# Hybrid flow backbone on one core: attention's PSUM banks dealt anew, value products in two bursts, four modulation products moved into the first heads

## The chip, the cores and the metric

The kernel runs on one core of one Trainium2 chip. The metric is the device time in microseconds (us) of the whole program, the median of several executions; the profile is of one more execution. The core has a matrix engine (TensorE, "PE" in the profile, with its weight loads "PEld"), VectorE (DVE), ScalarE (ACT), GpSimd (POOL), and DMA queues of which SyncE (SP) issues most. Each engine runs its own list of instructions in order, and the lists meet at semaphores.

## The reference

One layer of a flow-matching backbone, for 512 latent tokens and 128 context tokens of width 1024. What matters here is its first half:

```python
sh1, sc1, g1, sh2, sc2, g2 = adaln(cvec, lp['w_mod'], lp['b_mod'])   # silu(c) @ w_mod + b, 6 rows of 1024
h = modulate(rms_norm(x, lp['norm1']), sh1, sc1)
z = h @ lp['w_in']
q, k, v, xr, gb = jnp.split(z, ...)          # 8 q heads, 2 kv heads of 64; xr and gb of 512
...                                          # per-head QK norm, rotary positions on the latent tokens
attn = attend(q, k_all, v_all)               # latent: 512 + 128 cached keys; context: 128 keys
xc = dw_conv(xr, lp['conv_w'], lp['conv_b'])
lru, finals = rg_lru(xc, h0, ...)            # gated linear scans in both directions
rec = lru * jax.nn.gelu(gb)
x = x + g1 * (jnp.concatenate([attn, rec], axis=-1) @ lp['w_out'])
```

A mixture of 32 experts follows, which the change does not touch. All is in fp32.

## The kernel before

Everything before the experts is one hand-ordered stream on each engine. The parts that the change and the prediction speak of, in TensorE's order:

- `first_modulation(...)` and `modulation(n)` multiply silu(c) by `w_mod`. The 6 rows of 1024 are three groups of 2048 columns with eight products (chunks of 128 inputs) each: `n` = 8 to 15 is the second group, 16 to 23 the third. One call is four matmuls of 512 columns, each on 32 columns of the array, summed in PSUM bank 0. The products stand in pairs between the others. `mod_rows(g)` on VectorE adds the bias, `mod_out(g)` on ScalarE's queue writes the rows to DRAM, and SyncE reads them back as broadcast rows late in attention (`mod2_in`, L433 and after).
- `z(m, part)` is the input projection for the recurrent half, eight column blocks `m` (0 to 3 are `xr`, 4 to 7 the gate branch `gb`) times two parts (512 latent, 128 context tokens). `gates(u)` are the block-diagonal gate products. `z_evict` on ScalarE empties the banks, for the last two blocks through Gelu.
- `qkv(i, part)` is the projection for 128 tokens, `TILE` = context tile first, then the four latent tiles. After each, `squares` (ScalarE), the sums, `heads(i)` (VectorE, with a power on GpSimd) make the normed and rotated q and k, `turn(i)` on TensorE transposes them, `q_out(i)` (ScalarE) and `rests(i)` (VectorE) put them down in a high and a low half.
- The order of the projections is `z` 0 to 5, `qkv` 0 to 4, `z` 6, `z` 7; `JOBS` lists it and deals banks 1 and 2 in turn. The pairs of the last four modulation products stand behind `qkv(0)` and inside `qkv(1)` and `qkv(2)`. The last `turn`s stand between the parts of `z(6)` and `z(7)`.

The attention loop runs over `n` = head slots, 8 heads for each of 4 latent tiles and then the context tile (N = 40). In slot `n` TensorE issues the scores of head `n` (L1744, banks 0/1 or 2/3 in turn; waits until the exponential of head `n` - 2 has read them), the transposes of the probabilities of head `n` - 3 (L1753, five of 128 x 128, one for each key tile, all in banks 4 and 5; waits until ScalarE has copied out those of head `n` - 4), and a part of the value products (L1771). These are made for four heads at once: five key tiles, two matmuls on 64 columns of the array for each. They start at slot `m` + 4 of the group's last head `m`, two key tiles in the first slot and one in each of the next three, into bank 6 or 7 by turns of the token tile:

```python
for i in ((0, 1), (2,), (3,), (4,))[part]:
```

VectorE in slot `n`: the row maximum of head `n` (L1170), its negative times the scale (L1171), then the reciprocal of the sum and the scaling of head `n` - 1 (L1175, L1176). In slots 4, 8, 12 and 16 it also makes a block of `rec` (L1183). ScalarE in slot `n`: the copy of the transposes of head `n` - 3 (L721, 640 columns), the exponential of head `n` (L726), and once a tile the copy of the value products (L731, `mixT`).

Behind attention come the output projection (L1704), the router and the expert loop. SyncE's list issues the loads in order; each waits for the place it fills. The first expert weights wait for `mix_rec` (the last `rec` block, slot 16), the next for `mixT`, the later ones for stages of the output projection.

## Time and profile before

| | us |
|---|---|
| median of 3 runs | 611.59 (610.48 to 612.98) |
| the profiled execution | 611.45 |
| its span in the trace | 609.6 |
| TensorE busy | 580.8 (95%) |
| VectorE busy | 346.8 (57%) |
| ScalarE busy | 181.7 (30%) |

The span is from the first to the last instruction of the trace. Starts below are in us from the span's start. A matmul's end in the trace is modelled and overlaps the next one, so what a stretch of TensorE costs is read from one start to the next. An fp32 matmul or transpose of two passes is two instructions, so `x8` of the value products is four matmuls.

### The profile page before, as it was taken

Reading aid. Unit: us, or ns where it says so; the run is one execution under the profiler, and the core shown is the slowest. Engines: PE = TensorE matmul, PEld = TensorE weight load, DVE = VectorE, ACT = ScalarE, POOL = GpSimd, SP = SyncE. Lnnn points to the kernel's source line nnn. Section 1 sums busy time; section 2 is a strip of 40 time slices with the busy share of each in tenths; the row PEclk is TensorE's granted clock in tenths of the full one; section 3 lists DMA queues with packets and bytes.
Section 4 is the critical chain, followed back from the end, with each engine's and each line's share of the span. In section 5 each row is a group of like instructions: output and inputs, shape, how many; then the busy total and the mean of one; then the engine's idle time right before and its main releaser. Section 6 shows DMA issues by size and latency. Waiting matters only on the chain.

```text
span 609.6 us, 9311 instructions
## 1 busy us (share of the span) xinstructions
PE 580.8 (95%) x3278; PEld 325.8 (53%) x3279; DVE 346.8 (57%) x788; ACT 181.7 (30%) x379; POOL 109.0 (18%) x130
## 2 busy tenths in 40 slices
PE   4999999999999899999999999999999999989895
PEld 1544555455556676654555555555555555555453
DVE  2754898864464988764766687433433343432337
ACT  4203687811134877741111111111111111111110
POOL 4000011121242100000000011322232223222241
PEclk9989999999999999999999999999999999999999
DMA  8999833540008819809311999999999999999997
GB/s 315 374 371 354 313 142 143 207 171 1 1 27 231 339 51 235 361 11 390 153 69 41 357 380 384 410 417 419 420 417 403 416 418 419 420 417 417 419 409 297
DMA packets 48498, 175.89 MB, mean 289 GB/s; under 512 B 11633, under 2 KB 17789, under 8 KB 35408
## 3 DMA queue, kind: packets, MB, share of 16 engines
q1 hardware_dynamic: 36816, 155.06, 65.0%
q0 software_dynamic: 6688, 15.42, 7.2%
q10 hardware_dynamic: 4960, 4.96, 2.5%
q8 instruction: 21, 0.34, 0.2%
q14 instruction: 13, 0.11, 0.0%
HBM read 163.11 MB, written 21.14 MB: 302 GB/s over the span
## 4 chain that ended last, share of the span: by engine, by line
PE 83%; DMA 8%; SPq 4%; DVE 3%; issue 2%; ACT 0%; DVEq 0%; POOLq 0%; ACTq 0%
PE ps L1926 18%; PE ps L1704 11%; PE ps L1617 11%; PE ps L1949 9%; PE ps L1629 9%; PE ps L1744 4%; PE ps L1771 4%; SPq L385 3%; PE ps L1592 3%; DMA w<-h_rows,slot_token 3%; PE ps L1753 3%; PE ps L1886 3%; PE ps L1538 2%; DMA w<-w_mod 2%; DMA expert_w<-y_rows 2%
## 5 line engine op out<-in xcount | busy, mean ns | idle before, releaser
L1926 PE MATMUL ps<-expert_w,hT_mixT 128*64 128x256 f32 x1120 | 134.0, 388 | 6.0 <-issue 5.9
L1926 PEld LDWEIGHTS ps<-expert_w,hT_mixT 128*64 128x64 f32 x1120 | 84.3, 134 | 58.7 <-issue 15.8
L1617 PE MATMUL ps<-hT_mixT,w 128*128 128x128 f32 (+1 forms) x256 | 74.3, 444 | 1.2 <-DVE hT_mixT L1008 1.2
L1704 PE MATMUL ps<-w,hT_mixT 128*128 128x512 f32 x160 | 71.9, 597 | 0.0
L1949 PE MATMUL ps<-expert_w,hT_mixT 128*64 128x512 f32 x276 | 66.0, 599 | 0.4 <-ACT hT_mixT L808 0.4
L803 ACT ACTIVATE hT_mixT<-ps 128x128 f32<-128x128 f32 x36 | 10.0, 278 | 177.9 <-PE ps L1926 177.9
L1617 PEld LDWEIGHTS ps<-hT_mixT,w 128*128 128x128 f32 x256 | 39.5, 193 | 36.9 <-issue 33.7
L1444 DVE SCALAR_TENSOR_TENSOR w<-ps,hT_mixT,w 128x1024 f32<-128x1024 f32 x17 | 21.8, 1284 | 57.6 <-PE ps L1949 57.4
L1629 PE MATMUL ps<-w_qkv,hT_mixT 128*128 128x512 f32 (+1 forms) x160 | 53.1, 488 | 0.0
L1397 DVE SCALAR_TENSOR_TENSOR hT_mixT<-hT_mixT,ps 128x128 f32<-128x128 f32 x36 | 10.4, 288 | 67.0 <-ACT hT_mixT L803 67.0
L1704 PEld LDWEIGHTS ps<-w,hT_mixT 128*128 128x128 f32 x160 | 29.1, 191 | 29.9 <-issue 29.7
L1629 PEld LDWEIGHTS ps<-w_qkv,hT_mixT 128*128 128x128 f32 x160 | 29.8, 190 | 21.6 <-issue 19.7
L895 POOL DMA_INDIRECT y_rows<-w,slot_row_now x16 | 29.0, 1815 | 47.8 <-DVE w L1444 47.8
L1949 PEld LDWEIGHTS ps<-expert_w,hT_mixT 128*64 128x64 f32 x276 | 19.0, 136 | 31.2 <-issue 28.7
L1170 DVE TENSOR_REDUCE softmax_stat<-ps 128x1 f32<-128x640 f32 (+1 forms) x40 | 28.6, 716 | 10.3 <-PE ps L1744 10.2
L1744 PE MATMUL ps<-k_stack,q_stack 128*128 128x320 f32 (+1 forms) x144 | 30.7, 331 | 3.3 <-ACT q_work L726 3.3
L1744 PEld LDWEIGHTS ps<-k_stack,q_stack 128*128 128x128 f32 x144 | 21.3, 188 | 16.8 <-issue 11.5
L726 ACT ACTIVATE q_work<-ps,softmax_stat 128x640 f32<-128x640 f32 (+1 forms) x40 | 28.3, 708 | 4.4 <-DVE softmax_stat L1171 3.9
L721 ACT ACTIVATE w_qkv<-ps 128x640 f32<-128x640 f32 (+1 forms) x40 | 24.7, 618 | 14.5 <-PE ps L1753 14.2
L880 POOL DMA_INDIRECT w<-h_rows,slot_token_now x17 | 17.8, 1047 | 60.8 <-PE ps L1886 52.4
L1771 PE MATMUL ps<-w_qkv,v_tok 128*64 128x256 f32 x168 | 25.6, 400 | 0.0
L1753 PE MATMUL ps<-ident,q_work 128*128 128x128 f32 x168 | 25.2, 275 | 0.0
(315 smaller groups left out, 762.4 us busy)
## 6 DMA issues: line engine op xcount, KB each, us to landing
expert_w<-exp_w_down SPq DMA_DIRECT2D x30, 1024.0 KB
expert_w<-exp_w_gate SPq DMA_DIRECT2D x27, 1024.0 KB
expert_w<-exp_w_up SPq DMA_DIRECT2D x27, 1024.0 KB
w_mod_ring<-w_mod SPq DMA_DIRECT2D x14, 1024.0 KB, 6.5
y_rows<-zero_rows POOLq DMA_DIRECT2D x10, 512.0 KB, 6.0
expert_w<-y_rows SPq DMA_DIRECT2D x10, 512.0 KB, 11.6
recurrence<-w_mod SPq DMA_DIRECT2D x8, 512.0 KB, 10.2
w<-w_in SPq DMA_DIRECT2D x4, 1024.0 KB, 16.8
```

The lines of the kernel that those rows point to most:

```text
L721: act.activation(probT[:, m % HEADS, 0:k], wide[:, 4 * 512:4 * 512 + k], ACT.Copy).then_inc(S["pT_a"], 1)
L726: act.activation(probs(n), scores(n), ACT.Exp, scale=SCALE, bias=sm[:, 1, n:n + 1], accum_out=sm[:, 2, n:n + 1]).then_inc(S["prob"], 1)
L895: pool.indirect_dma_start(a["y_rows"], bass.IndirectOffsetOnAxis(index, 0), y, None, bounds_check=TOP * TOK - 1, oob_is_err=False).then_in ...
L1170: step(dve.tensor_reduce(sm[:, 0, n:n + 1], scores(n), AXY, ALU.max))
L1617: ins = pe.matmul(ps[:, bank, 0:n], w1v[:, c, m * P:(m + 1) * P], HM[:, c, lo:lo + n], start=(c == 0), stop=(c == DC - 1))
L1629: ins = pe.matmul(ps[:, bank, 0:n], HM[:, c, t * P:(t + 1) * P], wqv[:, c, lo:lo + n], start=(c == 0), stop=(c == DC - 1))
L1704: ins = pe.matmul(ps[:, 2 * (t % 2) + half, :], HM[:, c, t * P:(t + 1) * P], w1v[:, c, half * 512:(half + 1) * 512], start=(c == 0), stop= ...
L1744: ins = pe.matmul(ps[:, bank, 0:k], qs[:, h, t * P:(t + 1) * P], ks[:, g, s, lo:lo + k], start=(s == 0), stop=(s == 1))
L1753: ins = pe.transpose(ps[:, 4 + i // 4, (i % 4) * P:(i % 4 + 1) * P], prob[:, m % 3, i * P:(i + 1) * P], ident[:, :])
L1771: ins = pe.matmul(out.rearrange("p (b n) -> p b n", b=2), vt[:, i if t < LT else NT, g * HD:(g + 1) * HD], probT[:, 4 * g + e:4 * g + 4:2, ...
L1926: ins = pe.matmul(ps[r, 2 + k, 0:2 * P].rearrange("p (k f) -> p k f", k=2), xT[:, c, r], gate_up(i)[:, :, c, k:FF:FC], start=(c == 0), sto ...
L1949: ins = pe.matmul(ps[r, 5 + half, :].rearrange("p (a n) -> p a n", a=4), actT[:, c, r], down(i, c, half), start=(c == 0), stop=(c == FC - 1))
```

## The change

Five things change together.

1. The transposes of a latent head no longer fill banks 4 and 5 together. Four go to bank 4 or 5 by turns of the head; the fifth goes to a quarter of bank 7, which four heads fill. ScalarE copies 512 columns for each head, and after each fourth head the whole of bank 7 in one more copy. TensorE waits for the copy of head `n` - 5 in place of `n` - 4.
2. The value products of four heads come in two bursts, key tiles 0 and 1 in one slot and 2, 3 and 4 two slots later, one slot later than before, and all into bank 6.
3. The last four modulation products (`FILLED`) leave the stretch of the projections. They are issued behind the scores of slots 1, 2, 4 and 5, into bank 6, two of their weight chunks lie in new places (`xr`, `gate_w`), VectorE adds their sum to the rows in slot 6, and SyncE writes those rows out.
4. `z(6)` moves from behind `qkv(4)` to behind `qkv(0)`, into banks 4 and 6, and is copied out raw; one Gelu over three blocks comes later. `z(7)` alone stands behind `qkv(4)`, in quarters around `turn(3)` and `turn(4)`, and its Gelu goes to `hT_mixT`.
5. The scores of slot 0 no longer wait for the copies of `z(7)`; those of slot 1 do.

```diff
-JOBS = [("z", m) for m in range(6)] + [("q", k) for k in range(NT)] + [("z", 6), ("z", 7)]
+JOBS = [("z", m) for m in range(6)] + [("q", 0), ("z", 6)] + [("q", k) for k in range(1, NT)] + [("z", 7)]
+LINE = [job for job in JOBS if job != ("z", 6)]
+BANK = {job: 1 + i % 2 for i, job in enumerate(LINE)}
+FILLED, MODULATED = (1, 2, 4, 5), 6
...
+        def z_bank(m, part):
+
+            if m == 6:
+                return (4, 6)[part]
+            return (BANK["z", m], 6 if m == 1 else 3)[part]
...
-            for n in range(DC + 4, MG * DC):
+            for n in range(DC + 4, MG * DC - 2):
                 modulation_done(n - 2)
                 w_mod(n)
+            sp.wait_ge(S["conv"], 8 * LC)
+            w_mod(MG * DC - 2)
+            sp.wait_ge(S["gate_mm"], 2 * UNITS)
+            w_mod(MG * DC - 1)
             sp.wait_ge(S["z_mm"], 2 * len(JOBS))
...
+            sp.wait_ge(S["mod_ev"], MG + 2)
+            for v in range(2):
+                sp.dma_start(a["mod_rows"][v, (MG - 1) * WIDE:MG * WIDE].rearrange("(q n) -> q n", q=4),
+                             msb[v:v + 97:32, :]).then_inc(S["mod_out"], 16)
             sp.wait_ge(S["mod_out"], 32 * (MG - 1))
...
             squares(0)
+            z_evict(6, (0,))
             cached_k_out()
+            z_evict(6, (1,))
             squares(1)
             q_out(0)
             squares(2)
-            mod_out(2)
             q_out(1)
...
             squares(4)
-            act.wait_ge(S["z_ev"], 4 * (LC - 2) + 4)
-            act.activation(gb[:, 0:2, :], gb[:, 0:2, :], ACT.Gelu_apprx_tanh).then_inc(S["gelu"], 1)
-            z_evict(6, (0,))
+            act.wait_ge(S["z_ev"], 2 * 7)
+            act.activation(gb[:, 0:3, :], gb[:, 0:3, :], ACT.Gelu_apprx_tanh).then_inc(S["gelu"], 1)
             q_out(3)
-            z_evict(6, (1,))
             z_evict(7, (0,))
...
-                    k = KEYS if m < HEADS * LT else CTX
+                    k, bank = (512, 4 + m % 2) if m < HEADS * LT else (CTX, 4 + 3 * (m % 2))
...
-                    act.activation(probT[:, m % HEADS, 0:k], wide[:, 4 * 512:4 * 512 + k], ACT.Copy).then_inc(S["pT_a"], 1)
+                    act.activation(probT[:, m % HEADS, 0:k], ps[:, bank, 0:k], ACT.Copy).then_inc(S["pT_a"], 1)
+                    if m < HEADS * LT and m % 4 == 3:
+                        act.activation(probT[:, m % HEADS - 3:m % HEADS + 1, 512:KEYS],
+                                       ps[:, 7, :].rearrange("p (b n) -> p b n", b=4), ACT.Copy).then_inc(S["pT_a"], 1)
...
+                if n == MODULATED:
+                    dve.wait_ge(S["mod_mm"], 1 + DC // 2 + 2 * DC)
+                    dve.tensor_tensor(msb[:, :], ps[:, 6, :], msb[:, :], ALU.add).then_inc(S["mod_ev"], 1)
...
             qkv(0, 0)
             qkv(0, 1)
-            modulation(DC + 12)
-            modulation(DC + 13)
+            z(6, 0)
+            z(6, 1)
             qkv(1, 0)
...
-            modulation(DC + 14)
-            modulation(DC + 15)
             for i in range(2, NT):
                 qkv(i, 0)
+                if i == 2:
+                    pe.wait_ge(S["z_ev"], 2 * 7)
                 turn(i - 2)
                 qkv(i, 1)
-            for m, i in ((6, 3), (7, 4)):
-                z(m, 0)
-                turn(i)
-                z(m, 1)
+            z(7, 0, fore)
+            turn(3)
+            z(7, 0, aft)
+            z(7, 1, fore)
+            turn(4)
+            z(7, 1, aft)
...
+                if n in FILLED:
+                    modulation(MG * DC - len(FILLED) + FILLED.index(n))
...
-                    if m:
-                        pe.wait_ge(S["pT_a"], m)
-                    for i in range(NT if m < HEADS * LT else 1):
-                        ins = pe.transpose(ps[:, 4 + i // 4, (i % 4) * P:(i % 4 + 1) * P],
-                                           prob[:, m % 3, i * P:(i + 1) * P], ident[:, :])
+                    if m >= 2:
+                        pe.wait_ge(S["pT_a"], turned(m - 2))
+                    if m < HEADS * LT:
+                        if m % 4 == 0 and m:
+                            pe.wait_ge(S["pT_a"], 5 * (m // 4))
+                        for i in range(4):
+                            pe.transpose(ps[:, 4 + m % 2, i * P:(i + 1) * P], prob[:, m % 3, i * P:(i + 1) * P], ident[:, :])
+                        ins = pe.transpose(ps[:, 7, m % 4 * P:(m % 4 + 1) * P], prob[:, m % 3, 512:KEYS], ident[:, :])
...
-                m = (n - 7) // 4 * 4 + 3
-                part = (n - 7) % 4
+                m = (n - 8) // 4 * 4 + 3
+                part = (n - 8) % 4
...
-                        if g == 0 and t >= 2:
-                            pe.wait_ge(S["mixT"], t - 1)
+                        if g == 0 and t >= 1:
+                            pe.wait_ge(S["mixT"], t)
+                    if part == 2 and t < LT:
+                        pe.wait_ge(S["pT_a"], turned(m) + 1)
                     kt = range(NT) if t < LT else range(1)
-                    for i in ((0, 1), (2,), (3,), (4,))[part]:
+                    for i in ((0, 1), (), (2, 3, 4), ())[part]:
```

## Rows read from the trace of the kernel before

**Rows 1.** The page: span, then PE and DMA busy tenths in 40 slices.

```profile
span 609.6 us, 9311 instructions
...
PE   4999999999999899999999999999999999989895
...
DMA  8999833540008819809311999999999999999997
```

**Rows 2.** Busy by stretch: PE, PEld, DVE, ACT, POOL, clock, DMA share, GB/s.

```profile
193.50:206.26 12.76, 9.45 (x62) 7.49 (x62) 11.99 (x30) 10.05 (x20) 2.79 (x3) 1.00 1.00 341
...
230.52:238.60 8.08, 8.08 (x59) 5.69 (x60) 6.41 (x17) 5.92 (x12) 0.00 (x0) 1.00 1.04 240
```

**Rows 3.** Chain that ended last: start, length, line, instructions, among the projections.

```profile
127.56 1.85 PE ps L1538 x16
...
175.13 6.87 PE ps L1617 x16
182.66 8.65 PE ps L1617 x32
```

**Rows 4.** Timeline of ScalarE and VectorE behind the last qkv.

```profile
182.63 0.42 DVE L1112 TENSOR_TENSOR q_rotated<-q_work 128x256 f32<-128x256 f32 x1
...
183.59 1.41 DVE L1139 TENSOR_TENSOR q_stack<-ps,q_stack 64x512 fp32r<-64x512 f32 x2
...
192.00 0.39 ACT L666 ACTIVATE k_stack<-ps 128x256 fp32r<-128x256 f32 x1
...
192.42 0.42 DVE L1129 TENSOR_TENSOR k_stack<-ps,k_stack 128x256 fp32r<-128x256 f32 x1 [7.43 <-ACT k_stack L666]
```

**Rows 5.** Timeline of the first eight head slots.

```profile
193.51 1.46 PE L1744 MATMUL ps<-k_stack,q_stack 128*128 128x320 f32 x8
...
194.38 0.82 DVE L1170 TENSOR_REDUCE softmax_stat<-ps 128x1 f32<-128x640 f32 x1
...
195.43 0.79 ACT L726 ACTIVATE q_work<-ps,softmax_stat 128x640 f32<-128x640 f32 x1
...
202.06 0.82 DVE L1183 TENSOR_TENSOR hT_mixT<-gelu_gb,xc 128x640 f32<-128x640 f32 x1
...
206.19 1.08 PE L1771 MATMUL ps<-w_qkv,v_tok 128*64 128x256 f32 x8
...
207.21 0.85 PE L1744 MATMUL ps<-k_stack,q_stack 128*128 128x320 f32 x4
```

**Rows 6.** Timeline of TensorE: one settled slot, and a context slot's transpose (262.39).

```profile
209.12 0.86 PE L1744 MATMUL ps<-k_stack,q_stack 128*128 128x320 f32 x4
...
209.81 0.71 PE L1753 MATMUL ps<-ident,q_work 128*128 128x128 f32 x5
...
210.45 0.65 PE L1771 MATMUL ps<-w_qkv,v_tok 128*64 128x256 f32 x4
...
211.03 0.85 PE L1744 MATMUL ps<-k_stack,q_stack 128*128 128x320 f32 x4
...
262.39 0.29 PE L1753 MATMUL ps<-ident,q_work 128*128 128x128 f32 x1
```

**Rows 7.** Timeline: row maxima back to back on VectorE, and one exponential's chain.

```profile
198.86 0.82 DVE L1170 TENSOR_REDUCE softmax_stat<-ps 128x1 f32<-128x640 f32 x1
...
199.96 0.80 ACT L726 ACTIVATE q_work<-ps,softmax_stat 128x640 f32<-128x640 f32 x1 [0.16 <-DVE softmax_stat L1171]
...
200.49 0.81 DVE L1170 TENSOR_REDUCE softmax_stat<-ps 128x1 f32<-128x640 f32 x1
...
200.90 0.85 PE L1744 MATMUL ps<-k_stack,q_stack 128*128 128x320 f32 x4 [0.21 <-ACT q_work L726]
```

**Rows 8.** Timeline: SyncE's broadcast loads, first context scores, first output projection.

```profile
226.82 1.77 SPq L433 DMA_DIRECT2D mod_bcast<-mod_rows  x4
...
255.72 0.44 PE L1744 MATMUL ps<-k_stack,q_stack 128*128 128x128 f32 x2
...
267.33 1.02 PE L1704 MATMUL ps<-w,hT_mixT 128*128 128x512 f32 x2
```

More of the change, by code:

```diff
@@ L611, in z_evict @@
                 for k in parts:
[L612 removed]
+                    bank, n = z_bank(m, k), (LAT, CTX)[k]
                     if m < LC:
                         dst = xr[:, m, (LAT0, CTX0)[k]:(LAT0, CTX0)[k] + n]
[L615 to L618 removed]
+                    elif m < 7:
+                        dst = gb[:, m - LC, k * LAT:k * LAT + n]
+                    else:
+                        dst = HM[:, m, k * LAT:k * LAT + n]
+                    if m == 6 and k == 0:
+                        act.wait_ge(S["mod_ev"], 3)
                     act.wait_ge(S["z_mm"], 2 * j + k + 1)
[L620 removed]
+                    act.activation(dst, ps[:, bank, 0:n], ACT.Copy if m < 7 else ACT.Gelu_apprx_tanh)\
                        .then_inc(S["z_ev"], 1)
@@ L1532, in modulation @@
                 g, c = n // DC, n % DC
+                late = n >= MG * DC - len(FILLED)
                 if c == 0:
@@ L1537, in modulation @@
                 for q in range(4):
-                    ins = pe.matmul(ps[32 * q:32 * q + 32, 0, :], csil[:, c, :], w[:, q, :],
-                                    start=(c == 0), stop=(c == DC - 1))
+                    ins = pe.matmul(ps[32 * q:32 * q + 32, 6 * late, :], csil[:, c, :], w[:, q, :],
+                                    start=n in (DC, 2 * DC, MG * DC - len(FILLED)),
+                                    stop=n in (2 * DC - 1, MG * DC - len(FILLED) - 1, MG * DC - 1))
                 ins.then_inc(S["mod_mm"], 1)
@@ L1598, in free @@
                     return
-                kind, i = JOBS[j - 2 + part]
+                kind, i = LINE[j - 2 + part]
                 if kind == "z":
@@ L1605, in z @@
             def z(m, part, chunks=range(DC)):
-                j = JOB["z", m]
-                lo, n, bank = ((0, LAT, 1 + j % 2), (LAT, CTX, 6 if m == 1 else 3))[part]
+                lo, n, bank = (0, LAT)[part], (LAT, CTX)[part], z_bank(m, part)
                 if chunks[0] == 0:
@@ L1611, in z @@
                         pe.wait_ge(w1_in[m // 2], 16)
-                    if m >= 2:
-                        free(j, part)
+                    if m == 6:
+                        pe.wait_ge(S["gate_rd"], 2 * UNITS)
+                    elif m >= 2:
+                        free(LINE.index(("z", m)), part)
                 for c in chunks:
@@ L1622, in qkv @@
             def qkv(i, part):
-                j, t = JOB["q", i], TILE[i]
+                t = TILE[i]
                 if i == 0:
                     pe.wait_ge(S["wqkv_in"], 64)
-                lo, n, bank = ((0, QW, 1 + j % 2), (QW, QKVW - QW, 3))[part]
-                free(j, part)
+                lo, n, bank = ((0, QW, BANK["q", i]), (QW, QKVW - QW, 3))[part]
+                free(LINE.index(("q", i)), part)
                 for c in range(DC):
@@ L1712, in _, with turned @@
             pe.wait_ge(S["vc_in"], 16)
+            def turned(m):
+                return m + 1 + min(m // 4, 8)
             for n in range(N + 7):
@@ L1769, in _ @@
                         for e in range(2):
-                            out = ps[e * HD:(e + 1) * HD, 6 + t % 2, g * 2 * P:(g + 1) * 2 * P]
+                            out = ps[e * HD:(e + 1) * HD, 6, g * 2 * P:(g + 1) * 2 * P]
                             ins = pe.matmul(out.rearrange("p (b n) -> p b n", b=2),
```

58 lines of the change are left out of this document (32 added, 26 removed).

## The prediction

> **What bounds the kernel now.** I read the page first, then the chain that ended last, the stretches, and the timelines of the stretches that the change touches. The page shows TensorE at nine tenths or more in nearly every slice [rows 1]. The chain runs through the projections without a gap, one product starting where the one before ends [rows 3], so an instruction taken out there shortens the time by its own length. The first eight head slots are different: of 12.76 us TensorE is busy 9.45 and VectorE 11.99 [rows 2], and TensorE waits for exponentials. From slot 7 on TensorE is full again: four slots take 8.08 us, VectorE has 6.41 of work in them and ScalarE 5.92 [rows 2]. The DMA engines are idle around the end of attention and full from slice 22 to the end [rows 1].
>
> **What a slot is made of.** Start to start, the scores take 0.69, the five transposes 0.64, the value products of one key tile 0.58: 1.91 in all [rows 6]. Two key tiles take 1.02 [rows 5], so a tile costs 0.44 and a visit to the value products 0.14 beside. Scores that follow scores take 0.60 (eight show 1.46, four 0.86) [rows 5, 6], so 0.09 of the 0.69 belongs to coming from value products. Five transposes show 0.71 and one 0.29 [rows 6], so each takes 0.105 and five 0.53; of 0.64, 0.11 belongs to going over to value products. A visit thus has a fixed price of 0.14 + 0.09 + 0.11 = 0.34. The trace has no settled slot in which scores follow transposes directly. That passage is bounded by nothing (a visit saved gives 0.34) and by both switches staying (0.20, so that a visit saved gives 0.14). I take a saving of 0.30, near the first, since scores behind scores show no such price. A slot without value products is then 0.60 + 0.53 + 0.04 = 1.17, and the old group 4 x 1.17 + 4 x 0.30 + 5 x 0.44 = 8.08, as measured [rows 2].
>
> The rows show 0.34 at each change between products on the whole array and on halves of it. The Trainium skill, TensorEngine Tiling (Array Packing), section Key Properties, says that a change of tiling mode drains TensorE. The trace agrees as far as it goes. By that rule the whole 0.34 goes with the visit and the sum below would be about 0.6 lower, 605.0; the four moved modulation products, on quarters of the array, would pay it too, four times in place of twice.
>
> **Step 1, the projections.** Two pairs of modulation products leave, 2 x 1.85 = 3.70 [rows 3]. Moving z(6) costs nothing by itself: its 8.65 (6.87 for the latent part, the rest of the 8.65 of z(6)'s context part and z(7)'s latent part for the other) stand elsewhere in a full list, and the gates whose banks it takes were read long before. Nothing waits behind the two weight loads that SyncE now issues after the convolution and the gates: the next in its list are the output weights, which wait for the last projection anyway. But z(6) was also the cover of the last tile's chain. The last qkv ends at 175.13 [rows 3]; the rotated rows of its tile are done at 183.05 (182.63 + 0.42), and VectorE then subtracts for tile 3 until 185.00 (183.59 + 1.41) [rows 4], 9.9 after the qkv. Before, TensorE reached the first scores 18.4 after it. Now z(7) and the two turns (182.66 - 175.13 - 6.87 = 0.66 each) take 8.65 + 1.32 = 9.97, and turn(4) starts at 3.44 + 0.66 + 3.44 + 0.9 = 8.4, after the 7.9 at which its rows are ready: no wait. The first scores need the last tile's key rest. ScalarE's key copy (0.39) is done by then, and VectorE's subtraction (0.42) ends at 10.35 [rows 4]. So a wait of 0.4 replaces z(6): the last qkv ends at 175.13 - 3.70 + 8.65 = 180.08 and slot 0 starts at 190.45 in place of 193.51: 3.06 earlier.
>
> **Step 2, the first slots.** Times from slot 0. VectorE still has the last tile's two query rests (1.41) before the first row maximum, at 1.46; before it was at 0.87 [rows 4, 5]. From a maximum to its exponential is 1.05 to 1.10, from an exponential to the scores two slots on 0.94 [rows 5, 7]. So slot 2 starts at 1.46 + 1.05 + 0.94 = 3.45, before at 2.86. The product behind slot 1's scores lies in that gap at no cost; if the gap were gone it would cost 0.93 and its switch. The other three stand in slots that wait less: with 0.95 to 1.15 for each product and its switch, TensorE's list puts slot 3 at 5.2, slot 4 at 6.5, slot 5 at 8.85, slot 6 at 11.2, slot 7 at 12.55. In slot 6 VectorE adds the modulation rows (0.7, as two passes over 512 columns take 1.41 [rows 4]) behind its maximum (12.0): the exponential of head 6 goes before it, and slot 8 starts at 12.0 + 1.1 + 0.94 = 14.05. Before it was 13.70 (207.21 - 193.51) [rows 5], with the first two key tiles (1.02) already done. What is queued behind that addition is the scaling of head 5 and the maximum of head 7, at 14.25. VectorE's turn for a head is 1.63 (198.86 to 200.49) [rows 7], and 0.82 more with a block of rec [rows 5]: the maxima of heads 8, 9, 10, 11 start at 15.85, 18.25, 19.85, 21.55, and slots 10, 11, 12 at 17.9, 20.7, 21.9.
>
> **Step 3, the settled slots.** With two visits a group is 4 x 1.17 + 2 x 0.30 + 5 x 0.44 = 7.48, as slots of 2.35, 1.17, 2.79 and 1.17. A score cannot come sooner than 0.87 + 1.10 + 0.94 = 2.91 after the one two slots before [rows 5, 7], and any two neighbours here take at least 3.52. VectorE needs 4 x 1.63 = 6.5, or 7.3 with a block of rec; ScalarE's 5.92 grows by one 512-column copy and shrinks by four times 128 columns, some 0.2 more. So TensorE keeps the pace: slots 12 to 32 are five groups, 37.4, and slot 32 starts at 59.3. Before it was 62.21 (255.72 - 193.51) [rows 5, 8]: 2.9 earlier.
>
> **Step 4, the end of attention.** From slot 32 to the first output projection were 11.61 [rows 8]. There three visits fewer (0.9) meet two key tiles more that are still owed (0.88): nothing. The write of the last modulation rows goes from ScalarE's list, where nothing waited for it, to SyncE's, ahead of the broadcast loads. These are not later for it: they start behind the last block of rec in slot 16 [rows 8], ten slots after the moved write can go. Behind attention nothing changes, and the loads there hang on semaphores of these stages, so the whole moves.
>
> **The sum.** 3.06 + 2.9 = 5.95 off the profiled execution's 611.45 (span 609.6 and 1.85 around it) is 605.5; that execution lies 0.14 under the median of 611.59, so 605.6 against it. About 0.5%, 3.1 us, is what a measurement of this kernel can tell from no change.
>
> **Rivals.**
>
> - *VectorE takes the pace.* For it: 7.3 of 7.48 in the groups with rec, and 11.99 of 12.76 in the first slots [rows 2], where the added rows come on top. Against it: the spare 1.0 in the others. If its turns lose 0.2 a slot to uneven slots, the first four groups stay at about 8.1 and the first slots lose another 0.4: about 2 back, 607.5. Chance 0.20.
> - *The price does not go with the visit.* If 0.34 were paid for by each tile, or stayed at the passage from transposes to scores, groups stay near 8.0 and only step 1 is left, less the delay of the first slots: 3.06 - 0.3 is 2.75, with a little of the bursts 608.8. Against it: the two-tile visit pays once [rows 5, 6]. Chance 0.12.
> - *The weight stream takes it back.* If the experts' weights, which fill the DMA engines to the end [rows 1], came at times of their own, the loop would end when it does now: 611.5. Against it: the idle slices before show that the stream waits for the stages of attention and output. Chance 0.06.
> - *Slower: one output bank.* With bank 6 alone, the first burst of each new tile (slots 16, 24, 32, 40) waits for ScalarE's copy of the tile before. By step 3 the three-tile burst of slot 14 ends about 3.0 into that slot, the copy at 4.3, and the next burst wants the bank at 5.2: a margin of 0.9. Each us beyond it costs 4. To be slower by 0.5% it must come (5.95 + 3.1) / 4 + 0.9 = 3.2 late in every tile; then 614.7. ScalarE's load of some 6.1 in 7.48 [rows 2] speaks against it. Chance 0.04.
>
> **The numbers.** The forecast, 605.6, has 0.58: its own bounds are 604.0 (the whole 0.34 for 16 visits fewer, and 1.0 of the late first maximum made good) to 607.0. The range reaches up to the second rival's 608.8, which leaves out the rest of that rival, the last two and what is better than 604: under 0.2. Faster by over 0.5% are the forecast, the first rival and some of the second: 0.80. Within it: most of the second and the third, 0.16. Slower: 0.04.
>
> **What would show it.** Slot 0 near 190.5, with a short wait for the last key rest in front; slot 2 some 3.5 later; the modulation products in the gaps; slots 12 to 32 in groups of 7.4 to 7.6 with no idle TensorE; the first output projection near 261.3; everything behind it shifted by one amount. Wrong would be: a TensorE that waits in every group for an exponential (first rival), quiet slots of 1.4 or more without a wait (second), a shift that shrinks between the output projection and the end (third), a value product that waits for the tile's copy (fourth).

## The result, and the profile after

The changed kernel takes 602.96 us (median of 4, 602.44 to 603.30) against 611.04 (median of 4, 610.24 to 612.98) for the kernel before: a ratio of 0.9868, 95% interval 0.9853 to 0.9883. It is faster, as forecast, and by more than forecast: 602.96 lies 1.0 under 604.0, the low end of what the prediction allowed. The profiled execution took 603.18 with a span of 601.4; before it was 611.45 with 609.6. So 8.27 us are to be explained where the prediction had 5.95. Where a clock is named below, it is the granted clock of TensorE: 1.00 is its 2.4 GHz level, 0.50 its 1.2 GHz level.

The page, with the rows that answer to [rows 1] (span, PE and DMA in 40 slices):

```profile
span 601.4 us, 9319 instructions
...
PE   5989999999999999999999999999999999997996
...
DMA  8999833550006858829112999999999999999998
```

The digit 8 of TensorE in the fourteenth slice, where the first head slots lie, is gone. The work of the DMA engines is spread a little otherwise over slices 13 to 22, and they are full from the same slice on, the 23rd. The chain that ended last, over the projections (start, length, what), answers to [rows 3]:

```profile
126.94 8.65 PE ps L1650 x32
135.59 6.87 PE ps L1662 x16
...
175.61 3.47 PE ps L1662 x16
```

`z(6)` stands where the first pair of modulation products was, and no such pair is in this stretch of the chain any more; the last `qkv` ends where the next piece on TensorE, `z(7)`, starts, at 178.91. The stretches (PE, PEld, DVE, ACT, POOL, clock, DMA share, GB/s), for [rows 2]: the first eight slots, one settled group of four, and slot 32 to the first output projection.

```profile
189.26:203.59 14.33, 12.99 (x90) 7.98 (x90) 13.62 (x31) 10.58 (x22) 2.60 (x3) 1.00 1.01 356
...
225.84:233.23 7.39, 7.39 (x60) 5.83 (x58) 6.22 (x17) 6.45 (x14) 0.00 (x0) 1.00 1.05 273
...
248.00:259.39 11.39, 11.39 (x102) 7.67 (x99) 8.61 (x42) 8.80 (x31) 0.00 (x0) 1.00 0.46 188
```

The first stretch has grown by the products that it now holds, and both engines are nearly full in it: TensorE 12.99 of 14.33, VectorE 13.62. (The 12.76 of [rows 2] end within slot 7; from slot 0 to slot 8 it was 13.70 before, with TensorE busy 10.39 and VectorE 12.86.) A settled group is 7.39 where it was 8.08, with TensorE busy throughout. Inside it (timeline of TensorE; answers to [rows 6]):

```profile
229.32 0.83 PE L1781 MATMUL ps<-k_stack,q_stack 128*128 128x320 f32 x4
229.99 0.60 PE L1795 MATMUL ps<-ident,q_work 128*128 128x128 f32 x4
230.42 0.27 PE L1796 MATMUL ps<-ident,q_work 128*128 128x128 f32 x1
230.62 1.52 PE L1821 MATMUL ps<-w_qkv,v_tok 128*64 128x256 f32 x12
232.07 0.86 PE L1781 MATMUL ps<-k_stack,q_stack 128*128 128x320 f32 x4
232.76 0.60 PE L1795 MATMUL ps<-ident,q_work 128*128 128x128 f32 x4
233.20 0.27 PE L1796 MATMUL ps<-ident,q_work 128*128 128x128 f32 x1
233.23 0.83 PE L1781 MATMUL ps<-k_stack,q_stack 128*128 128x320 f32 x4
...
234.53 1.08 PE L1821 MATMUL ps<-w_qkv,v_tok 128*64 128x256 f32 x8
235.55 0.86 PE L1781 MATMUL ps<-k_stack,q_stack 128*128 128x320 f32 x4
```

From one score to the next: 2.75 with three key tiles (229.32 to 232.07), 1.16 with none, 2.32 with two. The scores come 0.03 behind the start of the last transpose (233.20 to 233.23), the value products 0.20 behind it (230.42 to 230.62). Scores that follow a slot with products take 0.69 (232.07 to 232.76), those behind a quiet slot 0.67 (229.32 to 229.99). The first slots (timeline of TensorE and VectorE; answers to [rows 4, 5]):

```profile
188.78 0.42 DVE L1155 TENSOR_TENSOR k_stack<-ps,k_stack 128x256 fp32r<-128x256 f32 x1
...
189.26 1.60 PE L1781 MATMUL ps<-k_stack,q_stack 128*128 128x320 f32 x8 [0.22 <-DVE k_stack L1155]
...
190.67 0.82 DVE L1196 TENSOR_REDUCE softmax_stat<-ps 128x1 f32<-128x640 f32 x1
...
190.78 1.07 PE L1569 MATMUL ps<-w_mod_ring,silu_c 128*32 128x512 f32 x8
...
192.66 0.85 PE L1781 MATMUL ps<-k_stack,q_stack 128*128 128x320 f32 x4 [0.81 <-ACT q_work L752]
```

Slot 0 waits for the last key rest, the first row maximum starts 1.41 after slot 0, the first product lies in the gap behind slot 1, and TensorE still waits there for the first exponential.

Where the 8.27 came from, stretch by stretch, is read from starts in the two traces:

| stretch | before | after | gain | forecast |
|---|---|---|---|---|
| span's start to first `qkv` (nothing changed in it) | 116.97 | 116.36 | 0.61 | 0 |
| first `qkv` to slot 0 | 76.54 | 72.90 | 3.64 | 3.06 |
| slot 0 to slot 8 | 13.70 | 14.33 | -0.63 | -0.35 |
| slot 8 to slot 32 | 48.51 | 44.41 | 4.10 | 3.26 |
| slot 32 to first output projection | 11.61 | 11.39 | 0.22 | 0 |
| from there to the span's end | 342.30 | 341.98 | 0.32 | 0 |

The first and the last line need not be the change's. Over the 13 profiles of this study (all variants) the first stretch varies between 116.33 and 117.14 and the last between 341.9 and 344.7. In the first profile of the kernel before, the granted clock fell to 0.50 twice in the first stretch (14.81 to 18.23 and 42.12 to 45.53); in that of the changed kernel it did not. The three profiles with a fall between 13 and 19 us have the three longest first stretches (116.69, 116.97, 117.14), and the kernel before without one took 116.51 (`c_before`). That the fall is the cause was not tried. What lies in the stretches that the change touches is 3.64 - 0.63 + 4.10 + 0.22 = 7.33.

### The profile page after: what moved, and what is told of

Its sections match the earlier page's. It is cut to its first block, busy times and chain, and to the rows that moved or that the text cites. A ratio compares the mean times of both kernels' runs of the same rounds, so it can differ in the third digit from the quotient of the medians.

```text
span 601.4 us, 9319 instructions
## 1 busy us (share of the span) xinstructions
PE 574.2 (95%) x3278; PEld 324.8 (54%) x3279; DVE 346.6 (58%) x789; ACT 182.0 (30%) x387; POOL 108.3 (18%) x130
## 4 chain that ended last, share of the span: by engine, by line
PE 75%; DMA 14%; DVE 3%; SPq 3%; issue 2%; ACTq 1%; ACT 1%; POOL 0%; DVEq 0%; POOLq 0%
PE ps L1976 18%; PE ps L1738 12%; PE ps L1999 9%; PE ps L1662 9%; PE ps L1650 6%; PE ps L1781 4%; PE ps L1821 3%; DMA gate_w<-lru_wx 3%; DMA y_rows<-w,slot_row_now 3%; DMA w<-h_rows,slot_token 3%; PE ps L1936 3%; DMA w_mod_ring<-w_mod 2%; PE ps L1795 2%; SPq L400 2%; PE ps L1624 2%; PE ps L1569 2%
## 5 line engine op out<-in xcount | busy, mean ns | idle before, releaser
L1976 PE MATMUL ps<-expert_w,hT_mixT 128*64 128x256 f32 x1120 | 135.5, 391 | 4.1 <-issue 3.9
L1650 PE MATMUL ps<-hT_mixT,w 128*128 128x128 f32 (+1 forms) x256 | 72.7, 437 | 1.2 <-DVE hT_mixT L1034 1.2
L744 ACT ACTIVATE w_qkv<-ps 128x512 f32<-128x512 f32 (+1 forms) x40 | 21.2, 531 | 10.3 <-PE ps L1796 7.2
L1466 DVE SCALAR_TENSOR_TENSOR w<-w,hT_mixT 128x1024 f32<-128x1024 f32 x18 | 23.1, 1284 | 0.6
L1936 PE MATMUL ps<-ident,w 128*128 128x128 f32 x152 | 20.6, 277 | 1.7 <-DMA w<-h_rows,slot_token 1.6
```

The costliest lines, as they stand in the source:

```text
L1466: dve.scalar_tensor_tensor(out=gsel, in0=g2[:, 1, :], scalar=now[:, 1:2], in1=g2[:, 0, :], op0=ALU.mult, op1=ALU.add).then_inc(S["gsel"], 1)
L1650: ins = pe.matmul(ps[:, bank, 0:n], w1v[:, c, m * P:(m + 1) * P], HM[:, c, lo:lo + n], start=(c == 0), stop=(c == DC - 1))
L1936: ins = pe.transpose(ps[:, half, (c % 4) * P:(c % 4 + 1) * P], xg[:, c:D:DC], ident[:, :])
L1976: ins = pe.matmul(ps[r, 2 + k, 0:2 * P].rearrange("p (k f) -> p k f", k=2), xT[:, c, r], gate_up(i)[:, :, c, k:FF:FC], start=(c == 0), sto ...
```

## The experiments

The theory was: the time comes from two places, the products that leave the projections and TensorE's visits to the value products, four per group before and two now; the first slots hold the moved products for little. The rivals were that VectorE's turns, or the banks alone, or the bursts alone make the difference. Every ratio is to runs of the kernel before on the same chip, with its 95% interval. In all kernels of this section the step counts that the expert loop loads have bounds (0 to 35); the first is the changed kernel, and the last the kernel before, with that alone.

**The changed kernel again** (`c_after`).

> The changed kernel, with bounds stated on the step counts that the expert loop loads (0 to 35), which is in all kernels of this study; nothing else differs. Both theories: within 0.5 of the changed kernel's 603.0, and the same attention: slot 0 to slot 8 in 14.3, groups of four slots of 7.4. Of the start: if the 0.6 by which the changed kernel's profiled execution was ahead before its first changed instruction belongs to that one execution, the first qkv product starts anywhere between 115.8 and 117.2 here; if it belongs to the change, at 116.3 to 116.5.

604.67, ratio 0.9876 (0.9846 to 0.9906): 6.95 under the kernel before on this chip (611.62), the same as the changed kernel by the ratio, though 1.7 over its time, where I had expected 0.5. Its trace repeats every stretch between the first `qkv` and the output projection: 72.91, 14.34, 44.41, and 11.40 behind slot 32. The last stretch is 343.60 in this execution, which is where its longer time lies. The first `qkv` starts at 116.33, as I expected if the 0.61 ahead of it belong to the change. But the sign does not hold: with the same code up to there `e4_one_visit` has 117.14, and with that of the kernel before `e8_bursts_alone` has 116.40.

**Four visits again, in the new banks** (`e1_four_visits`).

```diff
-                m = (n - 8) // 4 * 4 + 3
-                part = (n - 8) % 4
+                m = (n - 7) // 4 * 4 + 3
+                part = (n - 7) % 4
...
-                    if part == 2 and t < LT:
+                    if part == 3 and t < LT:
                         pe.wait_ge(S["pT_a"], turned(m) + 1)
...
-                    for i in ((0, 1), (), (2, 3, 4), ())[part]:
+                    for i in ((0, 1), (2,), (3,), (4,))[part]:
```

> The changed kernel with the value products in four visits for four heads, two key tiles and then one in each of three slots, from one slot earlier, as before; banks, copies, moved products stay. Theory (each visit to the value products has a fixed price of 0.35): groups of four settled slots are 8.09 again, 16 visits more cost 5.6 less some 0.3 hidden in the first slots: 608.3. Rival (the settled slots gained from dealing the transposes to two banks): groups stay at 7.4 to 7.6, 603 to 604.

611.75, ratio 1.001 (0.9993 to 1.0027). Slot 0 starts as in the changed kernel (72.91 behind the first `qkv`), but the output projection is 77.98 behind slot 0, where the changed kernel has 70.13. Settled groups are 8.18: 1.91, 1.91, 1.91 and 2.44. So the visits are worth 8.18 - 7.39 = 0.79 a group (0.09 of it is the slot of 2.44, which was 2.35 before), and the new banks with four visits give nothing: what the projections gave (3.64) is lost again in the slots. The time is 3.4 over the 608.3 that I expected, since I had not foreseen what comes at each new token tile, a wait in front of the first value product (timeline of TensorE):

```profile
235.74 0.85 PE L1781 MATMUL ps<-k_stack,q_stack 128*128 128x320 f32 x4
...
237.75 1.08 PE L1821 MATMUL ps<-w_qkv,v_tok 128*64 128x256 f32 x8 [0.52 <-ACT hT_mixT L757]
238.76 0.85 PE L1781 MATMUL ps<-k_stack,q_stack 128*128 128x320 f32 x4
```

That is the one output bank: the slot takes 3.02 (235.74 to 238.76) in place of 2.44, because the copy of the tile before (L757) is not done. The changed kernel has no such wait.

**Four visits, a slot later** (`e1b_four_later`). The same split, but started at slot `m` + 5 as in the changed kernel, with the tile's copy a slot later as well.

```diff
-                if n >= 14 and (n - 14) % HEADS == 0:
-                    t = (n - 14) // HEADS
+                if n >= 15 and (n - 15) % HEADS == 0:
+                    t = (n - 15) // HEADS
...
-                    if part == 2 and t < LT:
+                    if part == 3 and t < LT:
...
-                    for i in ((0, 1), (), (2, 3, 4), ())[part]:
+                    for i in ((0, 1), (2,), (3,), (4,))[part]:
```

> The changed kernel with the value products in four visits as in the first experiment, but from one slot later (where the changed kernel begins its bursts), and ScalarE's copy of a tile one slot later to fit. Theory (two prices stood in the first experiment: 0.35 for each visit, and 0.7 at each new tile while TensorE waits for the one output bank to be copied out): the slots of 3.03 go, groups of 8.05 to 8.15, slot 0 to the output projection 75.5 to 76, 608.5. Rival (the long slots come from the four visits themselves, not from the bank): slots of about 3.0 stay at new tiles.

612.88, ratio 1.0039 (1.0024 to 1.0054). Slot 8 starts 14.34 behind slot 0, as in the changed kernel, and the groups behind it are 8.18 again: the extra time of the run before up to slot 8 (15.32) was its earlier start. My expectation for the tile boundaries fell: they got longer, not shorter, 3.20 (237.14 to 240.34); the copy has moved back with the products. The time is 4.4 over the 608.5 that I expected. Besides the boundaries, the stretch from slot 32 to the output projection is 14.33, for 11.39 in the changed kernel.

```profile
239.32 1.08 PE L1821 MATMUL ps<-w_qkv,v_tok 128*64 128x256 f32 x8 [0.78 <-ACT hT_mixT L757]
```

**The bursts alone, in the kernel before** (`e8_bursts_alone`). One line; five transposes still share banks 4 and 5.

```diff
-                    for i in ((0, 1), (2,), (3,), (4,))[part]:
+                    for i in ((0, 1), (), (2, 3, 4), ())[part]:
```

> The kernel before with one line changed: the value products in two bursts, two key tiles and then three; transposes still fill banks 4 and 5 together, and all else is as before. Theory (a burst saves 0.35 for each visit, but the slots without value products need the second transposing bank: transposes wait until ScalarE's 0.70 copy of the head before has ended, some 2.2 after that head's slot began): slots of at least 1.6 in place of 1.16, groups of 8.1 to 8.4, no gain, 610.5 to 613. Rival (the price of a visit is all): groups of 7.4, 606 to 607.

613.47, ratio 1.0042 (1.0025 to 1.0059): a little slower than the kernel before. A group is 8.35 (slots 1.15, 3.24, 1.15, 2.81). The slots without products are as short as in the changed kernel, and the slots behind them pay it back (timeline of TensorE and ScalarE):

```profile
224.51 0.82 PE L1744 MATMUL ps<-k_stack,q_stack 128*128 128x320 f32 x4
224.79 0.71 ACT L721 ACTIVATE w_qkv<-ps 128x640 f32<-128x640 f32 x1 [0.38 <-PE ps L1753]
225.64 0.74 PE L1753 MATMUL ps<-ident,q_work 128*128 128x128 f32 x5 [0.31 <-ACT w_qkv L721]
226.31 1.52 PE L1771 MATMUL ps<-w_qkv,v_tok 128*64 128x256 f32 x12
227.75 0.85 PE L1744 MATMUL ps<-k_stack,q_stack 128*128 128x320 f32 x4
```

The copy of the last head's transposes starts with the new scores and takes 0.71, and the next transposes need its banks. With value products in every slot that copy was covered; in a quiet slot it is not. The transposes in two banks by turns take this wait away, and only with them is a quiet slot a gain.

**One visit** (`e4_one_visit`). All five key tiles in one burst.

```diff
-                    if part == 2 and t < LT:
+                    if part == 0 and t < LT:
...
-                    for i in ((0, 1), (), (2, 3, 4), ())[part]:
+                    for i in ((0, 1, 2, 3, 4), (), (), ())[part]:
```

> The changed kernel with all five key tiles of four heads in one visit, so slots of about 3.66, 1.16, 1.16, 1.16. By the price of a visit alone: groups of 7.04, 8 visits fewer, 600.2. By the loop of scores, maximum, exponential and the scores two slots on (2.9, with 1.6 of VectorE's turn for each head): the quiet slots can't stay at 1.16 one behind the other, groups of 7.9 to 8.2 with TensorE waiting for exponentials, 606.5 to 608.5.

613.26, ratio 1.002 (1.0006 to 1.0034). A group is 8.33: 3.65, 1.16, 1.78 and 1.75. This is slower than either of the two sums that I had written down. Another visit is saved, but three quiet slots in a row ask for an exponential each 1.16 and do not get it (timeline of TensorE):

```profile
235.95 0.86 PE L1781 MATMUL ps<-k_stack,q_stack 128*128 128x320 f32 x4 [0.40 <-ACT q_work L752]
...
237.02 0.63 PE L1795 MATMUL ps<-ident,q_work 128*128 128x128 f32 x4 [0.21 <-ACT w_qkv L746]
```

The stretch behind slot 32 is 13.93, for 11.39, and the last one 344.74, the longest of all profiles. Of the splits tried, in the new banks, two visits are the best.

**The modulation products back among the projections** (`e2_products_back`). All the rest as in the changed kernel.

```diff
-FILLED, MODULATED = (1, 2, 4, 5), 6
+FILLED, MODULATED = (), -1
...
             qkv(0, 1)
+            modulation(DC + 12)
+            modulation(DC + 13)
             z(6, 0)
...
             qkv(1, 1)
+            modulation(DC + 14)
+            modulation(DC + 15)
```

(The two weight chunks go back to their old places, and the rows are added once.)

> The changed kernel with the last four modulation products back among the projections, a pair behind the first qkv and a pair behind the second, and their sum and write as before. Theory (they were 4.1 on a full list and cost 0.7 in the first slots): slot 0 comes 4.1 later, slots 0 to 8 take 13.65 in place of 14.33, 606.4. Rival (in the first slots they cost nearly what they cost before, since TensorE's list there is long): slots 0 to 8 take 11 to 12, 603 to 604.5.

608.71, ratio 0.9951 (0.9931 to 0.9971), 4.04 over `c_after` on the same chip; slot 0 is 77.01 behind the first `qkv`, 4.10 later than in the changed kernel, so a pair is worth 2.05. Where that lies is to be seen at the first pair (timeline of TensorE, here the changed kernel, without the pair):

```profile
125.70 1.24 PE L1662 MATMUL ps<-w_qkv,hT_mixT 128*128 128x256 f32 x5
126.78 8.81 PE L1650 MATMUL ps<-hT_mixT,w 128*128 128x512 f32 x32
135.43 7.03 PE L1662 MATMUL ps<-w_qkv,hT_mixT 128*128 128x512 f32 x16
```

and the same place of `e2_products_back`:

```profile
125.74 1.24 PE L1652 MATMUL ps<-w_qkv,hT_mixT 128*128 128x256 f32 x5
126.92 1.92 PE L1559 MATMUL ps<-w_mod_ring,silu_c 128*32 128x512 f32 x16
128.77 8.92 PE L1640 MATMUL ps<-hT_mixT,w 128*128 128x512 f32 x32
137.53 7.03 PE L1652 MATMUL ps<-w_qkv,hT_mixT 128*128 128x512 f32 x16
```

The pair's own piece is 1.85 again (126.92 to 128.77). But the five instructions ahead of it take 1.18 from start to start for 1.08, and the `z(6)` behind it 8.76 for 8.65: the passage to the products on quarters of the array costs 0.10, the one back 0.11, and both stand in the neighbours' pieces.

The first eight slots are no shorter without the products (busy by stretch, columns as above):

```profile
193.41:207.70 14.29, 9.58 (x58) 7.52 (x58) 13.55 (x30) 10.51 (x22) 2.60 (x3) 1.00 1.01 355
```

14.29 against 14.33, with 3.4 us less of TensorE's work. So neither of the two forecasts came (13.65, and 11 to 12): the four products cost 0.04 where they stand now. VectorE's 13.55 fills the stretch either way.

**VectorE eased** (`e5a_query_rests_later`, `e5_vector_eased`). The first puts the last tile's second query rest (0.7) behind the maximum of head 1; the second also moves the four blocks of `rec` from slots 4, 8, 12, 16 to 10, 14, 18, 22.

```diff
             rests(NT - 2)
-            rests(NT - 1)
+            k_rest(4 + 2 * ((NT - 1) % 2) + 1, TILE[NT - 1] * P, 3 * NT - 1)
+            q_rest(NT - 1, 0)
...
+                if n == 1:
+                    q_rest(NT - 1, 1)
...
-                if n in (4, 8, 12, 16):
-                    m = n // 4 - 1
+                if n in (10, 14, 18, 22):
+                    m = n // 4 - 2
```

> The changed kernel with the two query subtractions of the last tile parted on VectorE: one ahead of the first row maximum as now, the other behind the second one. If VectorE's chain sets the first slots: the maximum comes at 0.9 in place of 1.41, slot 2 at 2.9 in place of 3.4, slot 8 0.3 to 0.6 earlier than 14.33; 602.6 beside the 603.0 of the changed kernel. If TensorE's list with the moved products sets them: slot 8 within 0.1 of 14.33.

> As the run before, and the four blocks of rec (0.82 each on VectorE) in slots 10, 14, 18 and 22 in place of 4, 8, 12 and 16. If VectorE's chain sets the first slots: slot 8 at 12.8 to 13.2 in place of 14.33, the groups behind it at 7.4 as they are, 601.8 beside the 603.0 of the changed kernel. If TensorE's list sets them: slot 8 within 0.2 of 14.33. If the later blocks delay what waits for them (the broadcast rows for slot 37): slots 37 to 40 grow.

604.45, ratio 0.9901 (0.987 to 0.9932), and 604.05, ratio 0.9894 (0.9865 to 0.9922): no gain. Slot 2 starts 2.94 behind slot 0 in both, where the changed kernel has 3.40, and still slot 8 starts 14.38 behind slot 0 in both.

```profile
189.30:203.68 14.38, 13.24 (x90) 8.00 (x90) 13.00 (x30) 10.44 (x22) 2.60 (x3) 1.00 1.01 356
```

VectorE has 0.6 less to do, TensorE 0.25 more by the profile, and the stretch is as long. What slot 2 gains is lost at slot 4, which starts 6.35 behind slot 0, in the changed kernel 6.33. The rest that was moved now stands ahead of the later maxima, and slot 4 waits for an exponential, as it does not in the changed kernel (timeline of TensorE, `e5_vector_eased`):

```profile
195.65 0.85 PE L1789 MATMUL ps<-k_stack,q_stack 128*128 128x320 f32 x4 [0.24 <-ACT q_work L752]
```

So these runs move the rest within the stretch; they do not tell what it costs there. `e3_z6_late` below tells it, since in it the rests are done before slot 0. The block of `rec` that leaves slot 4 changes nothing: the starts of all eight slots agree to 0.01 in the two runs.

**Both at once** (`e6_eased_products_back`): products back and VectorE eased.

> The modulation products back among the projections, as in the second experiment, and VectorE eased in the first slots, as in the run with the later rec blocks. Each alone left slot 8 at 14.3 to 14.4. Theory (two limits stand there side by side, TensorE's list with the products and VectorE's chain): both taken away, slot 8 comes at 12.3 to 13.0. Rival (a third thing sets the first slots, ScalarE or a bank): slot 8 stays at 14.2 to 14.4. Slot 0 is 4.1 later than in the changed kernel either way, the time 605 to 607.

607.16, ratio 0.995 (0.9933 to 0.9967). Slot 8 starts 13.55 behind slot 0: shorter than either edit alone gave (14.29, 14.38). From slot 2 to slot 8 it is 10.61 here, 10.93 in the changed kernel, 10.89 without the products and 11.44 with VectorE eased. So from slot 2 on two limits lie side by side in the changed kernel, VectorE's turns and TensorE's list. I had expected more (12.3 to 13.0 for slot 8); the clock took a part of it (last section). In the whole time nothing of it is to be seen beside `e2_products_back`.

**z(6) back at the end** (`e3_z6_late`). `z(6)` behind `qkv(4)`, in the order and the banks of before; all the rest as in the changed kernel.

```diff
-JOBS = [("z", m) for m in range(6)] + [("q", 0), ("z", 6)] + [("q", k) for k in range(1, NT)] + [("z", 7)]
+JOBS = [("z", m) for m in range(6)] + [("q", k) for k in range(NT)] + [("z", 6), ("z", 7)]
...
             qkv(0, 1)
-            z(6, 0)
-            z(6, 1)
             qkv(1, 0)
+            pe.wait_ge(S["gate_rd"], 2 * UNITS)
...
-            z(7, 0, fore)
+            z(6, 0)
             turn(3)
-            z(7, 0, aft)
-            z(7, 1, fore)
+            z(6, 1)
+            z(7, 0)
             turn(4)
-            z(7, 1, aft)
+            z(7, 1)
```

> The changed kernel with z(6) back behind qkv(4), with banks, copies and Gelu as before; the four modulation products stay in the first slots. Theory (z(6) is in its new place because it covers what the products covered: without either, the context part of the second qkv waits for the first tile's norm): TensorE waits 1.3 to 1.5 there, the wait of 0.2 in front of slot 0 goes, the first row maximum comes at 0.87 in place of 1.41 after slot 0; slot 0 is 1.1 to 1.3 later than in the changed kernel, slot 8 some 0.6 later: 603.6 beside 603.0. Rival (the move is needed for nothing): slot 0 is 0.2 earlier, slot 8 0.7 earlier, 602.3.

605.26, ratio 0.9903 (0.9881 to 0.9926). Slot 0 is 74.15 behind the first `qkv`, 1.25 later than in the changed kernel, and the reason is a wait that no kernel with something between `qkv(0)` and `qkv(1)` has (timeline of TensorE):

```profile
133.98 0.38 PE L1674 MATMUL ps<-ident,cache_k_rows 128*128 128x128 f32 x2
135.81 10.59 PE L1658 MATMUL ps<-w_qkv,hT_mixT 128*128 128x256 f32 x32 [1.45 <-DVE v_tok L1120]
```

The second `qkv` waits 1.45 for VectorE's copy of the first one's values. Before, the pair of modulation products stood there; now `z(6)` does. The first eight slots are 13.80 here against 14.33, since no rests of the last tile come between slot 0 and its maximum (busy by stretch, columns as above):

```profile
190.84:204.64 13.80, 12.87 (x93) 7.97 (x91) 13.05 (x31) 10.16 (x21) 2.60 (x3) 1.00 1.00 349
```

Slot 2 starts 2.86 behind slot 0 for 3.40, and from slot 2 to slot 8 it is 10.94 for 10.93, with the four products in place. So the late maximum costs the changed kernel 0.53 in these slots. The first output projection is 143.84 behind the first `qkv` against 143.03. So the move of `z(6)` is worth 0.8 in the trace, as cover for the hole that the products leave. The whole times, on different chips, do not tell the two apart.

**The kernel before again** (`c_before`).

> The kernel before with the bounds on the expert loop's step counts that all kernels of this study have. Within 1.5 of the kernel before. If the bounds cost something in the expert loop, it is the same here as in the changed kernel, and their difference stays at 8: first output projection 7.9 to 8.0 later than with the change once the start is taken off.

611.58, ratio 1.0013 (1.0001 to 1.0025). Its stretches are 116.51, 76.54, 14.10, 48.48 and 11.60; but for the third they are those of the kernel before to 0.04, behind a start that is 0.46 sooner. From the first `qkv` to the output projection it is 7.68 behind `c_after`, where I had written 7.9 to 8.0; the first two profiles differ by 7.33 there, and most of the rest is the third stretch (last section).

## Why the prediction was right and where it was not

The direction and the mechanism held. The sizes were too small at several steps; only the first slots cost more than forecast.

- **Step 1, the projections.** The order of things is as put, with a wait of 0.22 for the key rest in place of `z(6)`, for which I had 0.4. The step that failed is the price of a pair of products, 1.85. I read it as the length of its own piece of the chain [rows 3]; taken out, a pair gives 2.05, since the passages to it and from it, 0.10 and 0.11, lie in the pieces beside it (`e2_products_back`): 0.40 for two pairs. I had counted such a passage for the value products and not for these. Another 0.16 lies in the last tile's chain. I counted it from 175.13, where the piece of `z(6)` begins on the chain; `z(6)` itself starts at 174.97, and from there the same rows give 10.51 to slot 0. (In the sum 175.13 cancels.) Measured were 10.35 (178.91 to 189.26). That this is the number that I wrote is luck. The gain is at VectorE's key rest of tile 3, which starts 7.98 behind the last `qkv` now, and 8.14 before, when it stood just behind ScalarE's key copy (done at 183.07). Timelines of TensorE and VectorE, before and after:

```profile
174.97 7.03 PE L1617 MATMUL ps<-hT_mixT,w 128*128 128x512 f32 x16
183.11 0.42 DVE L1129 TENSOR_TENSOR k_stack<-ps,k_stack 128x256 fp32r<-128x256 f32 x1
```

```profile
178.91 3.60 PE L1650 MATMUL ps<-hT_mixT,w 128*128 128x512 f32 x8
186.89 0.42 DVE L1155 TENSOR_TENSOR k_stack<-ps,k_stack 128x256 fp32r<-128x256 f32 x1
```

  Together 3.62 for 3.06, and 3.64 was measured.
- **Step 2, the first slots.** The first maximum at 1.41 (forecast 1.46), slot 2 at 3.40 (3.45) and slot 7 at 12.58 (12.55) are right. So is the charge for the late maximum, 0.59 at slot 2: in `e3_z6_late`, which does not have it, slot 8 starts 0.53 sooner. Slot 8 is 0.28 later than forecast, at 14.33, and the reason that I gave, the exponential of head 6, is not what sets it. The trace puts the 0.28 into slot 7, whose transposes start 1.07 behind their scores (201.84 to 202.91), in a settled slot 0.67 to 0.69. They wait for ScalarE's copy of bank 7 (L746), a wait that I had left out (timeline of TensorE; not tested by a run of its own):

```profile
202.91 0.63 PE L1795 MATMUL ps<-ident,q_work 128*128 128x128 f32 x4 [0.21 <-ACT w_qkv L746]
```

  Slot 12 then starts at 21.75, forecast 21.9.
- **Step 3, the settled slots.** This is the other step that failed, in the size of a term. The saving of a visit was bounded by 0.14 and 0.34, and I took 0.30. A group lost 8.085 - 7.39 = 0.70 (8.085 is the mean of five groups before) with two visits fewer, 0.35 each, the whole upper bound. The quiet slot came as forecast, 1.16 for 1.17; the slots with products came 0.03 and 0.04 shorter, 2.32 and 2.75. Over slots 12 to 32 that is 36.99 for 37.4. The 0.34 is the price of a visit, there and back, and not of each change, as one sentence of mine has it. Its parts are not those that I read: scores behind products cost 0.02 (0.69 for 0.67), where I had 0.09, and transposes ahead of products 0.17 (0.20 for 0.03 behind the last one), where I had 0.11. That my sum still comes to the measured price is in part luck. The rule of the Trainium skill, TensorEngine Tiling (Array Packing), section Key Properties, that a change of tiling mode drains TensorE, fits better than my choice: by it the whole 0.34 goes with the visit, and the trace agrees (0.35). I should have taken the end to which the rows and the rule pointed.
- **Step 4, the end of attention.** 11.39 for 11.61: 0.22 sooner, not nothing. With four visits in the new banks it is 11.81 (`e1_four_visits`), with the two bursts in the old banks 12.72 (`e8_bursts_alone`), so neither alone gives it.
- **The sum.** Against 5.95, the touched stretches gave 7.33: 0.58 more in step 1, 0.57 in steps 2 and 3 up to slot 32, 0.22 in step 4. The other 0.93 of the 8.27 lie where the change does nothing that I can name (0.61 ahead of it, 0.32 behind). They are not shown to be the change's: two executions of the kernel before differ by 0.46 ahead of the first `qkv` (116.97 and 116.51), and `e8_bursts_alone`, whose code there is that of before, was as fast (116.40) as the changed kernel (116.36).
- **The range.** Its low bound, 604.0, was the whole 0.34 for 16 visits fewer and 1.0 of the late maximum made good. The first came, the second did not. In its place came 0.40 at the pairs, 0.16 in the last tile's chain and 0.22 at the end of attention. The stretches that the change touches would give 611.59 - 7.33 = 604.3, inside the bounds, but by luck, since it is for other reasons than those the bound was made of. The rest of the miss lies in the other stretches.
- **The rivals.** VectorE does not take the pace in the settled slots: 6.22 of 7.39 there, and TensorE never idle. In a group with a block of `rec`, where the rival was likeliest, it has 7.13 of 7.42 (slots 8 to 12):

```profile
203.59:211.01 7.42, 7.42 (x58) 5.86 (x57) 7.13 (x18) 6.11 (x13) 2.60 (x3) 1.00 0.73 258
```

  In the first eight slots it sets slot 2 and is one of two limits behind it. The price does go with the visit. The weight stream takes nothing back: the first output projection starts 7.94 sooner (267.33 to 259.39), the span ends 8.2 sooner. The one output bank does what the slower rival said, but in the kernels with four visits (waits of 0.5 to 0.8 at a new tile), and not in the changed one.

## What to carry to other kernels

When a stretch is bound by TensorE, count not only its instructions' own pieces but its passages between products on the whole array and on parts of it, which stand in the pieces beside them; here each round trip less gave 0.35 us (0.21 about the modulation products), as long as the slots without products were not left to wait for a copy. Such an edit can work only with its partner: here the bursts in the old banks made the kernel slower, four visits in the new banks gave nothing, and both together gave 4.10 of the 7.33 between slot 8 and slot 32. And a piece of work that is moved into a stretch with gaps may cost next to nothing there. Whether it does is told by taking work out of the stretch and not by moving it within: the query rest that was moved showed no gain, the rests that were out of the stretch showed 0.53. Where two limits lie side by side, as behind slot 2, either one eased alone shows no gain, and both have to be eased at the same time.

## What was not expected of the hardware

In two of the 13 profiles the granted clock of TensorE fell for 3.4 us in the first head slots. The stretches of `e6_eased_products_back` (columns as above, the granted clock third from the end):

```profile
193.49:196.43 2.94, 1.59 (x8) 1.17 (x9) 2.61 (x6) 2.89 (x6) 0.00 (x0) 1.00 1.00 230
196.43:199.84 3.41, 3.41 (x14) 3.05 (x14) 3.24 (x8) 1.68 (x4) 2.00 (x3) 0.52 1.01 399
```

and of the kernel before in `c_before`:

```profile
193.04:197.02 3.98, 2.53 (x16) 1.97 (x15) 3.56 (x9) 3.33 (x6) 0.13 (x1) 1.00 0.99 275
197.02:200.44 3.42, 3.42 (x15) 3.16 (x15) 3.28 (x9) 2.09 (x4) 2.46 (x3) 0.50 1.00 347
```

0.52 and 0.50 are the 1.2 GHz level for nearly the whole of the stretch. In both TensorE had just waited, 1.35 and 1.40, for the first exponential behind slot 1. In `c_before` slot 8 starts 14.10 behind slot 0 for 13.70 in the first profile of the same code, 0.40 later, and the delay stays to the output projection (74.19 for 73.82). That first profile has the same wait of 1.40 at full clock [rows 2], `e8_bursts_alone` one of 1.39, and `e2_products_back` an even longer one, also at full clock (timeline of TensorE):

```profile
196.81 1.78 PE L1775 MATMUL ps<-k_stack,q_stack 128*128 128x320 f32 x8 [1.82 <-ACT q_work L742]
```

So the wait alone does not decide it. The changed kernel waits 0.81 there, with a product in the gap, and in neither of its two profiles does the clock fall in these slots. Whether that is why was not tried.
